# Late adaptive-modulation groups computed in the projections of chunks 1 and 2

**Profiler page.** The page is one execution under the profiler, slowest core; times in us unless marked ns, Lnnn a source line. Parts: engine busy times, 40 slices in busy tenths (PEclk is TensorE's granted clock), DMA queues, the critical chain, the costliest instruction groups (busy, mean ns, idle before and its releaser), DMA issues.

```text
span 1144.6 us, 20241 instructions; the slowest of 8 cores (1133.8 to 1144.6 us)
## 1 busy us (share of the span) xinstructions
PE 945.0 (83%) x7021; PEld 466.1 (41%) x7138; DVE 396.7 (35%) x744; ACT 443.4 (39%) x743; POOL 229.6 (20%) x302
## 2 busy tenths in 40 slices
PE   0367768797588878685788997699999999999998
PEld 0223334344344344343343443344444444444453
DVE  2665565554232552525225343122222222111111
ACT  2245656555355876676836553111111111000000
POOL 2235354533422222121033330100000000000000
PEclk9989899999689999898898998899999999999999
DMA  9984323123667567561596120992222220532311
GB/s 291 317 237 133 100 105 81 65 75 70 111 122 142 111 121 133 97 95 19 109 253 237 74 84 1 150 163 38 37 37 38 38 37 1 174 112 83 129 56 56
DMA packets 59475, 123.93 MB, mean 108 GB/s; under 512 B 21104, under 2 KB 33904, under 8 KB 55280
## 3 DMA queue, kind: packets, MB, share of 16 engines
q1 hardware_dynamic: 51600, 82.15, 23.0%
q0 software_dynamic: 7200, 36.29, 19.2%
q10 hardware_dynamic: 576, 4.19, 1.1%
HBM read 122.98 MB, written 26.33 MB: 130 GB/s over the span
## 4 chain that ended last, share of the span: by engine, by line
PE 57%; ACT 15%; DVE 9%; issue 9%; DMA 4%; POOL 3%; SPq 2%; ACTq 1%; DVEq 0%; POOLq 0%
PE ps L1281 56%; ACT arena L774 3%; DVE arena L1042 2%; POOL arena L621 2%; DVE arena L905 1%; ACT arena L714 1%; ACT arena L660 1%; ACT arena L836 1%; DMA arena<-xt 1%; ACT arena L678 1%; DMA arena<-w_qk 1%; DMA arena<-w_gu 1%; SPq L404 1%; DVE arena L1202 1%; ACT arena L723 1%
## 5 line engine op out<-in xcount | busy, mean ns | idle before, releaser
L1281 PE MATMUL ps<-arena 128*128 128x512 bf16 (+7 forms) x6685 | 925.2, 307 | 169.6 <-ACT arena L774 28.0
L1281 PEld LDWEIGHTS ps<-arena 128*128 128x128 bf16 (+1 forms) x6802 | 446.6, 101 | 640.8 <-issue 290.3
L774 ACT ACTIVATE arena<-ps 128x1024 bf16<-128x1024 f32 (+1 forms) x160 | 139.2, 893 | 85.5 <-PE ps L1281 84.1
L1216 DVE TENSOR_TENSOR arena<-ps,arena 128x512 bf16<-128x512 f32 (+1 forms) x110 | 64.0, 596 | 251.4 <-PE ps L1281 226.8
L848 ACT ACTIVATE arena<-ps 128x512 f32<-128x512 f32 (+1 forms) x110 | 57.3, 521 | 235.4 <-PE ps L1281 234.9
L1273 DVE SCALAR_TENSOR_TENSOR arena<-ps,arena 128x512 f32<-128x512 f32 x32 | 23.9, 750 | 127.7 <-PE ps L1281 117.1
L605 POOL DMA_DIRECT2D arena<-w_gu x11 | 5.9, 535 | 266.1 <-PE ps L1281 265.7
L496 POOL TENSOR_TENSOR arena<-arena 128x512 f32<-128x512 f32 (+1 forms) x34 | 35.5, 1043 | 83.4 <-ACT arena L726 83.4
L621 POOL TENSOR_TENSOR arena<-arena 128x512 f32<-128x512 f32 x28 | 36.8, 1315 | 66.0 <-ACT arena L820 64.0
L471 POOL TENSOR_TENSOR arena<-arena 128x512 f32<-128x512 f32 (+1 forms) x17 | 26.6, 1562 | 65.4 <-ACT arena L660 65.4
L1042 DVE TENSOR_REDUCE arena<-arena 128x8 f32<-128x512 f32 (+1 forms) x34 | 23.2, 683 | 33.5 <-ACT arena L714 33.5
(11 more groups left out here) (125 smaller groups left out, 542.6 us busy)
## 6 DMA issues: line engine op xcount, KB each, us to landing
arena<-xt SPq DMA_DIRECT2D x32, 512.0 KB, 9.1
arena<-w_gu POOLq DMA_DIRECT2D x11, 1024.0 KB, 8.6
arena<-arena SPq DMA_DIRECT2D x256, 33.8 KB, 3.6
arena<-w_ada POOLq DMA_DIRECT2D x16, 512.0 KB, 6.1
x_scratch<-arena SPq DMA_DIRECT2D x16, 512.0 KB, 6.7
arena<-x_scratch SPq DMA_DIRECT2D x16, 512.0 KB, 6.7
yp<-arena SPq DMA_DIRECT2D x32, 256.0 KB, 2.1
arena<-w_ada ACTq DMA_DIRECT2D x4, 1024.0 KB, 14.8
```

What stands on the lines that cost most here:

```text
L774: e.activation(out=PT[n % 3][:, 0:w], in_=bank(pair(n), 1024)[:, 0:w], func=AF.Exp).then_inc(*sig("pt", n))
L1216: e.tensor_tensor(out=hid(f, ci), in0=bank(bank_of("up", f, ci))[:, 0:n], in1=sil[k % 2][:, 0:n], op=ALU.mult).then_inc(*sig("hid", f, ci))
L1281: return e.matmul(out=out, lhsT=lhsT, rhs=rhs, start=start, stop=stop, skip_group_check=True)
```

**Starting point.**

- time, median of 3: 1149.14 us (1147.38 to 1256.64)
- profiled execution, own time: 1146.16 us
- its span on the slowest core: 1144.6 us
- cores, span: 1133.8 to 1144.6 us
- granted clock, die 0 / die 1: 0.945 / 0.946

**Reference program.**

```python
sh1, sc1, g1, sh2, sc2, g2 = split(silu(c) @ w_ada + b_ada, 6)   # 24 groups of 256 columns
h = rmsnorm(x, norm1_g) * (1 + sc1) + sh1
u_a, u_g, q, k, v, f = split(h @ w_in)
u = u_a * sigmoid(u_g);  q, k = per-head rmsnorm(q, k);  logf = log_sigmoid(f + b_f)
conv = silu(layernorm(depthwise_conv31(u)))
attn = softmax(q k^T / 8 + cum_q - cum_k, causal) @ v            # cum = cumsum(logf)
x = x + g1 * (concat(conv, attn) @ w_out)
h = rmsnorm(x, norm2_g) * (1 + sc2) + sh2
x = x + g2 * ((silu(h @ w_gate) * (h @ w_up)) @ w_down)
```

**Change tried.** Groups 8 to 15 are computed at the end of steps 1, 2, 3, 4 and 7 of chunk 1, groups 16 to 23 at the same places of chunk 2, two groups at steps 1, 3 and 7, one at steps 2 and 4. Three weight buffers lie in parts of kT and Vaug that only chunk 3 fills. Loads are issued by GpSimd at the end of a step, each behind the matmuls of the group that had the buffer. Bank 6 is used at steps 1 to 4 and bank 7 at step 7, a second group in columns 16 on. VectorE adds the bias at the end of the same step.

```diff
+    wa_late = [kT[:, :, 1536 + 256 * i:1792 + 256 * i] for i in range(2)]
+    wa_late.append(arena[:, 175808 // 4:179904 // 4].bitcast(BF16).rearrange("p (k c) -> p k c", k=8))
...
+    LATE = {}
+    for j in (1, 2):
+        for s, gs in ((1, (0, 1)), (2, (2,)), (3, (3, 4)), (4, (5,)), (7, (6, 7))):
+            LATE[j, s] = [8 * j + g for g in gs]
...
-    MODS = {9 + 8 * g: 8 + g for g in range(16)}
...                                                   # sync: zero rows of chunk 3
+            if j == 2:
+                e.wait_ge(*at("mod_mm", 22))
...                                                   # gpsimd
-        e.memset(Vaug[:, :, :, 64:65], 1.0).then_inc(*sig("v_one"))
+        e.memset(Vaug[:, 0:12, :, 64:65], 1.0).then_inc(*sig("v_one"))
...
+                if i == 12:
+                    e.wait_ge(*at("mod_mm", 23))
+                    e.memset(Vaug[:, 12:16, :, 64:65], 1.0).then_inc(*sig("v_one.late"))
+                    e.wait_ge(*at("v_one.late"))
...
+        def load_wa(g):
+            if g >= 11:
+                e.wait_ge(*at("mod_mm", g - 3))
+            e.dma_start(out=wa_late[g % 3], in_=I["w_ada"][g]).then_inc(*sig(("wgu0.ada", "wgu1.ada", "w_o.ada")[g % 3], g, by=16))
         for j in range(5):
             for s in range(8):
+                if j == 0 and s >= 5:
+                    load_wa(3 + s)
...                                                   # tree and head_gain of the step
+                for g in LATE.get((j, s - 1), LATE.get((j - 1, 7), []) if s == 0 else []):
+                    if g + 3 <= 23:
+                        load_wa(g + 3)
...
-            if n in MODS and MODS[n] < 23:
-                load_wa(MODS[n] + 1)
...                                                   # vector, end of a projection step
+                late = LATE.get((j, s), [])
+                for i, g in enumerate(late):
+                    mod_add(g, 7 if s == 7 else 6, 16 * i, late[-1])
+                    if g == 19:
+                        e.wait_ge(*at("mod", 19))
+                        scale_rows(A2, 4, n2gT, "A2")
...
-            if n in MODS:
-                mod_add(MODS[n], 7)
...                                                   # tensor, heads(i)
             if i in (4, 8):
                 e.wait_ge(*at("rstd_act.ln", i + 5))
+                e.wait_ge(*at("mod", 2 * i + 5))
...                                                   # tensor, forget(j)
                 e.wait_ge(*at("rstd_act.ln", 4 * j + 3))
+                if j >= 2:
+                    e.wait_ge(*at("mod", 8 * j - 1))
...                                                   # tensor, end of a projection step
+                for i, g in enumerate(LATE.get((j, s), [])):
+                    freed = None if i > 0 else ("mod", g - 1) if s in (2, 3, 4) else ("kT", 4 * j - 1) if s == 1 else (
+                        "rstd_act.ln", 4 * j + 7)
+                    modulation(g, wa_late[g % 3], (("wgu0.ada", "wgu1.ada", "w_o.ada")[g % 3], g), 7 if s == 7 else 6, freed,
+                               16 * i)
...                                                   # tensor, attention loop
-            if n in MODS:
-                modulation(MODS[n], wa1, ("wa_next", MODS[n]), 7, last)
-                last = ("mod", MODS[n])
```

More of the change, by code:

```diff
@@ L194, in emit @@
     Pf, PTs = z((32, 16), F32), z((4, 4, 32), BF16)
-    wa1 = z((8, 256), BF16)
     sacc = z((4, 256), F32)
@@ L538, in tap_weights @@
                             op=ALU.mult).then_inc(*sig("tap_w", c))
[L540 to L543, removed]
         def load_cache(w):
@@ L559, in gpsimd_program @@
         e.wait_ge(*at("u", 4, 3))
-        load_wa(8)
         load_cache(0)
@@ L886, in vector_program, with mod_add @@
         e.tensor_copy(out=w_f, in_=w_f32).then_inc(*sig("w_f"))
-        def mod_add(g, b):
-            e.wait_ge(*at("mod_mm", g))
+        def mod_add(g, b, o=0, behind=None):
+            e.wait_ge(*at("mod_mm", g if behind is None else behind))
             for cc in range(2):
-                e.tensor_scalar(out=mod[:, g // 4, (g % 4) * 2 + cc, :], in0=bank(b)[:, cc * 8:cc * 8 + 5],
+                e.tensor_scalar(out=mod[:, g // 4, (g % 4) * 2 + cc, :], in0=bank(b)[:, o + cc * 8:o + cc * 8 + 5],
                                 scalar1=b_adaT[:, g * 2 + cc:g * 2 + cc + 1], scalar2=None, op0=ALU.add).then_inc(
@@ L1098, in vector_program @@
                                 op0=ALU.add).then_inc(*sig("yf", j, c))
-            if n in MODS:
-                mod_add(MODS[n], 7)
-                if MODS[n] == 19:
-                    e.wait_ge(*at("mod", 19))
-                    scale_rows(A2, 4, n2gT, "A2")
             if n in ST:
@@ L1281, in mm, with modulation @@
             return e.matmul(out=out, lhsT=lhsT, rhs=rhs, start=start, stop=stop, skip_group_check=True)
-        def modulation(g, wa, loaded, b, freed):
+        def modulation(g, wa, loaded, b, freed, o=0):
             if freed:
@@ L1288, in modulation @@
                 for kc in range(8):
-                    m = mm(bank(b)[:, cc * 8:cc * 8 + 8], wa[:, kc, cc * 128:(cc + 1) * 128], siluT[:, kc, :], kc == 0,
+                    m = mm(bank(b)[:, o + cc * 8:o + cc * 8 + 8], wa[:, kc, cc * 128:(cc + 1) * 128], siluT[:, kc, :], kc == 0,
                            kc == 7)
```

**Estimate beforehand.** TensorE was taken to limit the attention, a chain through ScalarE and VectorE the projections. 1149.1 less 17.6 gain plus 13 loss gave 1144.5 us; likeliest 1144, with 1130 to 1158 us eight times in ten.

**After the run.** The kernel now needs 1.0% more time.

The changed kernel takes 1158.77 us (median, 1156.25 to 1267.54) against 1148.26 us for the kernel before in the same comparison: ratio 1.0105, 95% interval 1.0054 to 1.0155, so 6 to 18 us slower. The forecast was 1144 us. The profiled execution took 1157.54 us, span 1156.0 us on core 4, the same core that the rows of before show. Disturbed executions, which explain the high end of such ranges, are left out of every ratio.

The account below looks back on a forecast made before the run.

Parts of the forecast that it names:

- The late groups with their waits: Attention: 256 eight-column matmuls leave, 8.6 us, and bias-add waits go, counted as 9 us; gain about 17.6 us.
- a chain through ScalarE and VectorE: Projections: TensorE, busy 17 of 25 us, follows ScalarE and VectorE, both at 15 to 16 us in short dependent pieces.
- the moved matmuls: Projections: the matmuls brought there from the attention fit TensorE's slack.
- The adds: Projections: sixteen pairs of bias adds at 0.35 us, 5.6 us of VectorE, 3 us of it on the chain.
- The failed step: Boundaries into chunks 2 and 3: forget matmuls start almost 7 us later, about half lost, 3.5 us each, 7 us together.
- The loads: Weight loads, 6.1 us to land: short stalls at step 3 of both chunks and step 1 of chunk 2, some 3 us together.
- The place named in chunk 2, step 1: Projections: one of three places where a short load stall was expected, within some 3 us for all.
- The named way to a slower kernel: Late loads hold TensorE and VectorE, some 6 us at four or five places; few bank-7 waits recovered; 1173 us; over 2% slower: 0.05.

**Why the prediction was wrong.**

The main cause of the slowdown: the bias adds of the two groups at step 7 became a condition for the forget matmuls of the next chunk, in the same PSUM bank. TensorE, which had run the forget matmuls and the first channel quarter of the next chunk beside VectorE's step 7, now started them only when that step was over. The passage from one chunk to the next (step 7) grew by 5.7 and 6.3 us, and the step behind it by 1.2 and 0.8: at the first of the two ScalarE waited another 1.3 us for the next channel quarter, where it had not waited in the kernel before. The kernel before with that wait alone, no group moved, lost 13 us in chunks 1 to 3 of its trace, and with the pair moved one step earlier the changed kernel's passages fell back by 4.9 and 5.8 us, the steps behind them wholly. The second cause, about 7 us, is weight loads that landed late at step 3 of both chunks: with five weight buffers in place of three, and nothing else changed, the kernel took 1150.45 us and TensorE no longer waited for a load there. With both causes taken away, the pair one step earlier and five buffers, the kernel took 1137.4 us, 0.9938 of the kernel before (0.9918 to 0.9958).

Step by step:

- The late groups with their waits were put at 17.6 us of the attention, which TensorE limits. The direction held and most of the size: the attention fell by 14.5 us (median over the cores, 281.0 to 266.5), and by 18.6 us on core 4, from whose rows the forecast was made (286.9 to 268.3). Over it TensorE of core 4 waited 38.3 us for ScalarE's exponentials, where it had waited 27.3, so a part of what came free went to another wait. Why the other cores gained less was not followed; on core 4 the attention of the kernel before was the longest of the eight.
- The projections were said to follow a chain through ScalarE and VectorE, and the moved matmuls to fit TensorE's slack. This held. With both delays gone, chunks 1 and 2 were 0.9 and 1.3 us longer than before, with all 16 groups in them.
- The adds were put at 3 us on the chain. They and everything else that moved with the groups cost 2.2 us in chunks 1 and 2, to judge by the same kernel; 0.9 us of it is the scaling of A2, which moved with them and was in no term.
- **The failed step:** the forget matmuls would start almost 7 us later at each boundary, but "ACT needs DVE's step 7 to end before it goes on anyway, so about half is lost: 3.5 us at each of two boundaries, 7 us". The wait was foreseen and its size halved without a row. The forget matmuls did start 5.8 us later against the end of VectorE's step 7, and nothing of it was hidden: the measured cost is 14 us, 7 at each boundary. Between the end of VectorE's step 7 and ScalarE's next gate exponential lay 1.7 us before; that is all the overlap there was to lose against. After the change the adds (0.5 us), the forget matmuls (1.0) and the channel quarter (5.1) stood there in a row, 7.1 us. Most of it could have been summed from the kernel before: 0.5 us of adds, 1.0 us of forget matmuls and 4.8 us of channel quarter, as at its boundary from chunk 0 to chunk 1, less 1.7 us, is 4.6 us. That stretch grew by 5.5 us (from 1.7 to 7.1); the step behind adds the rest.
- Part of the size is the clock. After 3.9 us of idle before the forget matmuls, these and the channel quarter ran at a granted clock of 0.62, and the quarter took 5.1 us for 15 matmuls, against 3.6 us for 16 at 1.00, an estimated 1.7 us more; over chunk 1 the clock fell from 1.00 to 0.84, and to 0.97 where both delays were taken away. By the Trainium skill, TensorE: Matmul & The Clock Gate, section What's actually happening, the array's clock gate passes 1.2 or 2.4 GHz, and "the default state is throttled, and activity releases the throttle"; the trace agrees, with 0.43 us from one of these matmuls' weight loads to the next behind the idle time and 0.23 us a matmul at 1.00. What the clock adds was not run by itself.
- The loads were put at 3 us. They cost 7.2 us, 3.8 and 3.4 at step 3 of the two chunks. The landing of 6.1 us was taken from the attention, where one load at a time was under way. Here three were issued in a burst, and their landings took 6.4, 9.8 and 11.6 us. They were also issued late: TensorE had freed the first buffer some 5 us before, but GpSimd, in order, was waiting for ScalarE's square and then summing. The place named in chunk 2, step 1, did not stall; it did, for 5.1 us, in the kernel with the pair one step earlier, where the passage ahead of it was quick again.
- The sum: -14.5 in the attention, +25.8 in the chunks (1.5 + 10.7 + 12.8 + 0.8), against -17.6 and +13 forecast; the last instruction ends 9.9 us later. The named way to a slower kernel, loads that land late with VectorE standing in front of the adds, was at work at two places instead of four or five; that it would come on top of a boundary twice as dear was not in it.

TensorE's own list of waits would have led astray after the fact as well: 15.2 us for loads against 8.8 us for the adds, and yet loading earlier brought back 7.2 us at step 3, while the passages kept their 14 us but for 0.8. By the Trainium skill, Perfetto Trace Analysis, section Optimization Strategy, one looks for the gaps of the engine that one optimizes, within the regime of interest. In the projections that engine is ScalarE or VectorE, not TensorE, and the intervals between ScalarE's operations put the two causes in their true order.

**What to carry to other kernels.**

Work moved into an engine's slack is cheap (2.2 us for 16 groups here), but the hand-over of its result is not: ask which engine runs ahead at that place, and whether the moved work's last reader now stands before something that used to run ahead. Price such a wait by what will stand in a row behind it, less the overlap that the rows show, with durations taken from a place where the engine had stood idle, since TensorE may restart at the lower clock. Give a load the time that a burst needs, counted from where the issuing engine, in order, will really reach it.

**What the runs showed of the hardware.**

- A load of 512 KB into a buffer of eight separate pieces of 512 bytes a partition cost GpSimd 0.87 to 0.97 us of issue where one contiguous piece of 4096 bytes cost 0.55 to 0.62, and the packets of the software queue rose from 7,200 to 16,160 over the run at the same 36.29 MB. By the Trainium skill, DMA: Bandwidth & Descriptors, section Why a DMA increments its semaphore by 16 and not by 1, one descriptor moves one contiguous run; the trace agrees: ten of the loads go to such buffers, and 128 partitions with seven more pieces each are the 896 packets that each adds. Alone, such a load landed as fast as a contiguous one: 5.6 us against 5.4 at the least. In a burst each further load took 1.6 to 3.4 us longer to land than the one ahead of it, each counted from its own issue, beside the other transfers of that time.
- Behind 3.9 us of idle TensorE ran the forget matmuls at a granted clock of 0.50 and the next 15 large matmuls, 5.1 us, at 0.67; the kernel that waits at a few such places showed 0.84 over a whole 66 us chunk where the kernel before had 1.00. The length of one wait does not tell the outcome: behind the same 3.16 us of idle in step 7 of chunk 1, eight matmuls took 1.89 us at a granted clock of 1.00 in the kernel before and 3.48 us at 0.52 in the kernel after.
